# A hybrid diffusion block on eight cores: input rows by channel instead of transposes, squares on VectorE, and four modulation sums moved behind early jobs

## The chip, the cores and the metric

One program runs on all 8 cores of one Trainium2 chip; the cores compute different parts of one output and share nothing while they run. The time of a run is the device time of the slowest core, in microseconds (us). A profile is of the slowest core of one execution. PE is the matmul engine (TensorE; PEld are its weight loads), DVE is VectorE, ACT is ScalarE, POOL is GpSimd, SP is SyncE, which here only issues DMAs. TensorE's granted clock is given as a share of its full 2.4 GHz.

## The reference

One layer on 1024 latent tokens and 256 context tokens of 1024 channels, in float32:

```python
sh_m, sc_m, gt_m, sh_f, sc_f, gt_f = split(silu(c) @ ada_w + ada_b, 6)     # context: the same with c_ctx
h  = rmsnorm(x,   g_mix_pre) * (1 + sc_m) + sh_m
hc = rmsnorm(ctx, g_mix_pre) * (1 + csc_m) + csh_m
p, pc = h @ w_in, hc @ w_in
y_hy  = hyena(p[:, :768], filters made by a small network)      # two gated long convolutions over 1024 tokens
y_na  = neighbourhood_attention(q, k, v of p, k and v of pc)    # 8 x 16 neighbours and all context tokens
y_lru = rg_lru(p[:, 2304:], pc[:, 2304:], both directions)      # scan that begins in the context
y = concat(y_hy, y_na, y_lru) @ w_out
x = x + gt_m * rmsnorm(y, g_mix_post)
h = rmsnorm(x, g_ffn_pre) * (1 + sc_f) + sh_f
out = x + gt_f * rmsnorm((silu(h @ w_g) * (h @ w_u)) @ w_down, g_ffn_post)
```

`rmsnorm(x, g)` divides each token's row by the root of the mean of its squares and multiplies by `g`.

## The kernel before

Every core computes the features of the recurrence and of two of the three Hyena parts for all 1280 tokens (r0, r1, h0, h1), as it needs whole sequences there, and the rest (v, g, k, q, h2) only for its own 384 local rows, of which 128 are its own tokens. Float32 products are made of three passes: each operand is split into a high part and a remainder (`ha_hi`, `ha_lo` for all tokens, `hw_hi`, `hw_lo` for the local rows, `w_hi`, `w_lo` for the weights). ScalarE makes the high parts, GpSimd and VectorE the remainders.

Each engine's program is written by hand in order, and semaphores (`wait_ge`, `then_inc`) join them. Nothing reorders it: what stands behind a waiting instruction waits as well, also in the DMA queues, of which SyncE's carries nearly all loads. The stages of TensorE's program are these.

1. *Filter taps and spectra.* From 0 to 50 the taps of the filters, then eight spectra (`spectrum(n)`: three times eight matmuls of 512 columns, alternately in PSUM banks 0/1 and 2/3). ScalarE copies one half of each (`spectrum_copy`), VectorE adds and subtracts (`spectrum_out`, lines 1426 and 1427), SyncE stores the result (`spectrum_store`). The semaphore `kv_rd` counts the spectra that VectorE has read, and `ks_out` the stores.
2. *Input, between the spectra.* Ten tiles of 128 tokens: 0 and 1 are the context, 2 to 5 the first 512 tokens, 6 to 9 the last 512. ScalarE squares and sums each row (`mean_square`, line 771; the semaphore `x_sq`), VectorE and ScalarE make the root of the sums (`rx`, line 865), ScalarE scales the rows (`normalise`). TensorE transposes them to channels (`turn_input(G, half)`, line 2003; `TURNS` are the three groups of tiles and `half` four of the eight blocks of channels). VectorE applies the modulation as it reads PSUM (`modulate`), ScalarE makes the high part (`input_heads`, line 846) and GpSimd and VectorE the remainder. `mod_sums` and `mod_columns` make the scale and shift columns `amix` and `mod` of this modulation from `ada_w`; `amix_ok` says that they are there. `lam_series` (lines 1387 to 1399) is a series of small VectorE operations for the recurrence.
3. *Jobs.* A job is one feature on one piece of the tokens (`lat_job`, line 2077; the order is written by `schedule()`). PSUM banks 0 and 1 alternate; `ljob` counts jobs that are done, `lfree` those that are evicted. Jobs 0 to 5 are r0 and r1 on thirds of the tokens, 6 to 13 the four Hyena features on halves. Before jobs 3 and 4 the local rows, loaded by token, are transposed (`turn_window`, `WIN_TURN_BEFORE`). After jobs 7 to 10 TensorE computes the gates of the recurrence (`lru_gates`, line 2093), whose work on ScalarE (`lru_decay`, lines 919 and 933) and VectorE (`lru_conv`, line 1494; `lru_input`, lines 1510 and 1511) runs beside the jobs. The weights of feature `fi` come by `lat_raw(fi)` (line 596) into one of two slots.
4. *Window jobs with the long convolution.* Between the jobs of the local rows lie the forward and inverse transforms of the convolution and 16 modulation jobs (`mod_sum`, line 2154): the columns of the later scale, shift and gate vectors, 256 columns of `ada_w` each. A modulation job needs 1 MB of weights, two halves of 512 KB (`mod_weights`, buffers `lada`, two slots), and eight matmuls; ScalarE copies its four rows and sends them to `lrows` (`mod_out`). `MODS_AFTER` says behind which features they stand; a feature on the local rows and on the context gets its number twice.
5. *Attention and output projection* (351 to 406), with `xown`, the own tokens, and the weights `in_w_out` (the copy of line 1058), *and the feed-forward part* (406 to 511).

ScalarE's other steps named below are `window_heads` (line 971, high parts of the local rows, before its work on jobs 3 and 5), `lat_split` (line 898), `lat_out` (line 905). GpSimd's are `lat_rest(fi)`, the remainders of weights, and `window_rests` (line 1217), four remainders of the local rows each, before and behind `lat_rest(2)`. SyncE's order behind the spectra is:

```python
            sp.wait_ge(kjob, RAD)
            sp.dma_start(xin_w[:], x_win...).then_inc(xw_ld, 16)      # the local rows, by token
            for r in range(2):
                sp.wait_ge(ks_out[r], 256)                            # all spectra are stored
            ... 16 loads of 64 x 64, in_lru_wa and in_lru_wi          # line 668
            for fi in range(2, len(SEQ_FEATS) + 3):
                lat_raw(fi)
```

Of the kernel before, what the change touches and what calls it, by code (L numbers as in the profile page):

```python
# [21 lines left out]
ALU = mybir.AluOpType  # L22
# [3 lines left out]
P = 128  # L26
D = 1024
# [45 lines left out]
MOD = -1  # L73
THIRDS = ((0, 448), (448, 896), (896, ALL))
# [3 lines left out]
def schedule():  # L78
# [5 lines left out]
    mods = iter(range(MODS))  # L84
# [7 lines left out]
    for feat in WIN_FEATS:  # L92
# [7 lines left out]
        else:  # L100
# [12 lines left out]
MODS_AFTER = {("v", 1): 1, ("v", 2): 1, ("h2", 0): 1, ("k", 0): 1, ("h2", 1): 1, ("k", 1): 1, ("q", 0): 1,  # L113
              ("k", 2): 1, ("q", 1): 1, ("k", 3): 1}
# [4 lines left out]
MOD_JOB = [j for j, job in enumerate(JOBS) if job[0] == MOD]  # L119
# [5 lines left out]
WIN_TURN_BEFORE = {3: 0, 4: 1}  # L125
# [107 lines left out]

def program(nc, A, out):
    ctx = ExitStack()
    with ctx:
# [32 lines left out]
        xin_w = at("xin_w", P_LRU, [3, D])  # L269
        sq_w = at("sq_w", P_LRU + 12288, [D])  # L270
# [34 lines left out]
        late_tiles = [at("late0", H_ + 30720, [2, ALL]), at("late1", H_ + 71680, [2, ALL])]  # L305

        def xin_all(n):

            return late_tiles[n - 8][:, :, 6 * P:10 * P] if n >= 8 else xin[n % 6][:].rearrange("p (a c) -> p a c", a=2)

        def xin_cols(n, k):

            return xin_all(n)[:, k // 4, (k % 4) * P:(k % 4 + 1) * P]

        xstat = [at(f"xstat{r}", a, [D]) for r, a in enumerate((S_ + 32768, S_ + 36864, H_ + 12288))]
# [21 lines left out]
        lada = [[at(f"lada{r}{h}", H_ + 5120 * (4 + 2 * r + h) + 1024, [KT // 2, MOD_W]) for h in range(2)] for r in range(2)]  # L337
        larow = at("larow", H_ + 40960 + 5120 * 6 + 1024, [2, MOD_W])
# [37 lines left out]
        def small(name, shape):  # L376
# [68 lines left out]
        xw_ld, xw_tp, xw_mod, xw_hi, xw_lo = [sem("xw_" + n) for n in ("ld", "tp", "mod", "hi", "lo")]  # L445
# [3 lines left out]
        late_ld = [sem("late_ld0"), sem("late_ld1")]  # L449
# [11 lines left out]
            sem(n) for n in ("wp_hi", "wp_lo", "wp_lop", "na_hi", "h2_hi", "h2_lo")]  # L461

# [99 lines left out]
        def _(sp):  # L562
# [51 lines left out]
            def x_dma(n):  # L614

                src, t = TILES[n]
                landed = late_ld[n - 8] if n >= 8 else x_ld[n % 6]
                sp.dma_start(xin_all(n), src[t * P:(t + 1) * P, :].rearrange("p (a c) -> p a c", a=2)).then_inc(landed, 16)
# [42 lines left out]
            sp.dma_start(xin_w[:], x_win.rearrange("(t p) c -> p t c", p=P)).then_inc(xw_ld, 16)  # L661
# [13 lines left out]
            for fi in range(2, len(SEQ_FEATS) + 3):  # L675
                lat_raw(fi)
# [3 lines left out]
            def mod_weights(n):  # L680

                if n >= 2:
                    sp.wait_ge(ljob, MOD_JOB[n - 2] + 1)
# [10 lines left out]
            mod_weights(0)  # L694
            mod_weights(1)
# [59 lines left out]
        def _(act):  # L755
# [4 lines left out]
            squares = [0]  # L760

            def mean_square(n):

                if squares[0]:
                    act.wait_ge(x_sq, squares[0])
                squares[0] += 1
                if n < 6:
                    act.wait_ge(x_ld[n], 16)
                else:
                    act.wait_ge(xs_ld[n % 3], 16 * (n // 3 - 1))  # L770
                act.activation(xstat[n % 3][:], xin[n][:] if n < 6 else xstat[n % 3][:], ACT.Square, accum_out=ssq[:, n:n + 1]).then_inc(x_sq, 1)
# [61 lines left out]
            def normalise(n):  # L833

                if n >= 8:
# [23 lines left out]
            for n in range(5):  # L859
                mean_square(n)  # L860
# [1518 lines left out]
```

## Time and profile before

| | |
|---|---|
| median of three runs | 514.73 us (511.54, 514.73, 524.26) |
| profiled execution: time | 513.0 us |
| its span, slowest core (5) | 511.2 us |
| spans of the other cores | 499.4 to 510.7 us |
| mean granted clock, all cores | 0.954 to 0.969 |
| busy TensorE | 447.7 us (88%), weight loads 354.8 |
| busy VectorE | 398.9 us (78%) |
| busy ScalarE | 262.8 us (51%) |
| busy GpSimd | 155.6 us (30%) |
| moved by DMA | 107.8 MB, 211 GB/s on average |
| chain that ended last | TensorE 53%, VectorE 17%, DMA 16%, SyncE's queue 6%, issue 4%, ScalarE 3% |

The time of an execution is its slowest core's span with some 2 us around it. The chain follows the work that ended last back to the start, at each step to what let it go; its shares are of the span.

### The profile page before, as it was taken

To read this page: it belongs to the slowest core of one execution; us is meant where nothing else is said; L and a number is where in the kernel's file an instruction comes from. 1 tells how busy PE (TensorE), PEld (TensorE's weight loads), DVE (VectorE), ACT (ScalarE), POOL (GpSimd) and SP (SyncE) were. 2 spreads that over 40 slices of the span, in tenths; PEclk is the share of its full clock that TensorE was granted. 3 is DMA by queue.
4 is the path that set the end of the run, shared out by engine and by line. 5 is a ranking of instruction groups with operands and counts; after the bars stand their busy time and mean duration, and the time that the engine had idled before them with its cause. 6 is when DMAs were issued, how large, how long until landed. Compare 5 with 4: busy or idle time off the path is not lost.

```text
span 511.2 us, 6746 instructions; the slowest of 8 cores (499.4 to 511.2 us)
## 1 busy us (share of the span) xinstructions
PE 447.7 (88%) x2546; PEld 354.8 (69%) x2546; DVE 398.9 (78%) x539; ACT 262.8 (51%) x391; POOL 155.6 (30%) x90
## 2 busy tenths in 40 slices
PE   3488949999899999999949899889699399998994
PEld 0344547888798556898838788679577388877773
DVE  3799074888339589799998966997746869999996
ACT  2252596674422997723213113123588477776772
POOL 0067133756048030220100010005526044542641
PEclk9999969999899999999979899989989699999998
DMA  7999865654411111097997998966969989999941
GB/s 188 297 326 292 283 177 154 198 152 118 141 33 41 43 41 42 1 244 230 265 255 207 267 291 262 257 199 172 337 203 337 302 312 295 317 300 324 320 172 41
DMA packets 77323, 107.82 MB, mean 211 GB/s; under 512 B 4955, under 2 KB 51657, under 8 KB 77163
## 3 DMA queue, kind: packets, MB, share of 16 engines
q1 hardware_dynamic: 76035, 103.48, 67.3%
q10 hardware_dynamic: 1256, 3.91, 2.5%
q8 instruction: 20, 0.33, 0.2%
q14 instruction: 12, 0.10, 0.1%
HBM read 102.58 MB, written 4.73 MB: 210 GB/s over the span
## 4 chain that ended last, share of the span: by engine, by line
PE 53%; DVE 17%; DMA 16%; SPq 6%; issue 4%; ACT 3%; DVEq 0%; ACTq 0%
PE ps L2077 16%; DVE wb_lo L504 13%; PE ps L2080 7%; DMA raw<-in_ktab 5%; PE ps L2255 5%; DMA lada<-in_ada_w 4%; PE ps L2093 3%; SPq L577 3%; PE ps L2154 3%; PE ps L1935 3%; PE ps L2120 2%; DMA wb<-in_w_out 2%; PE ps L1948 2%; PE ps L2062 2%; PE ps L1955 2%
## 5 line engine op out<-in xcount | busy, mean ns | idle before, releaser
L504 DVE TENSOR_TENSOR wb_lo<-wb,wb_hi 128x1024 fp32r<-128x1024 f32 (+1 forms) x57 | 91.9, 1668 | 4.0 <-ACT wb_hi L1058 3.9
L504 POOL TENSOR_TENSOR wb_lo<-wb,wb_hi 128x1024 fp32r<-128x1024 f32 (+1 forms) x23 | 57.6, 2505 | 79.7 <-ACT wb_hi L1058 79.7
L1058 ACT ACTIVATE wb_hi<-wb 128x1024 fp32r<-128x1024 f32 (+1 forms) x80 | 73.0, 986 | 10.6 <-PE ps L2255 5.1
L2077 PE MATMUL ps<-ha_hi,w_hi 128*128 128x512 f32 (+3 forms) x176 | 62.5, 366 | 4.9 <-ACT kT L905 2.8
L1175 POOL TENSOR_TENSOR w_lo<-raw,w_hi 128x1024 fp32r<-128x1024 f32 x10 | 25.8, 2578 | 128.0 <-ACT w_hi L898 128.0
L2077 PE MATMUL ps<-ha_lo,w_hi 128*128 128x512 f32 (+3 forms) x176 | 61.0, 357 | 0.0
L2077 PEld LDWEIGHTS ps<-ha_hi,w_hi 128*128 128x128 f32 x176 | 35.6, 202 | 14.3 <-issue 4.9
L2077 PEld LDWEIGHTS ps<-ha_lo,w_hi 128*128 128x128 f32 x176 | 35.8, 204 | 3.0
L2255 PE MATMUL ps<-wb_hi,h2T_hi 128*128 128x512 f32 (+1 forms) x96 | 36.6, 387 | 0.0
L2255 PE MATMUL ps<-wb_hi,h2T_lo 128*128 128x512 f32 (+1 forms) x96 | 36.1, 382 | 0.0
L2080 PE MATMUL ps<-ha_hi,w_lo 128*128 128x512 f32 (+3 forms) x176 | 35.3, 343 | 0.0
L2080 PEld LDWEIGHTS ps<-ha_hi,w_lo 128*128 128x128 f32 x176 | 29.5, 192 | 3.0
L1573 DVE TENSOR_TENSOR fx<-fx 128x512 f32<-128x512 f32 x50 | 30.5, 684 | 0.3
L1182 POOL TENSOR_TENSOR w_lo<-raw,w_hi 128x1024 fp32r<-128x1024 f32 x8 | 19.1, 2390 | 36.9 <-ACT w_hi L800 36.9
L2154 PE MATMUL ps<-lada,silp 128*32 128x256 f32 x256 | 18.0, 400 | 9.7 <-DMA lada<-in_ada_w 9.7
L898 ACT ACTIVATE w_hi<-raw 128x1024 fp32r<-128x1024 f32 x14 | 14.7, 1053 | 20.4 <-DMA raw<-in_w_in 15.1
L2255 PE MATMUL ps<-wb_lo,h2T_hi 128*128 128x512 f32 (+1 forms) x96 | 22.8, 376 | 1.5 <-DVE wb_lo L504 1.4
L1426 DVE TENSOR_TENSOR kev<-ktmp,ps 128x512 f32<-128x512 f32 x8 | 5.5, 688 | 23.5 <-ACT ktmp L853 23.5
L1198 POOL TENSOR_TENSOR eo_lo<-eo,eo_hi 128x1024 fp32r<-128x1024 f32 x6 | 15.1, 2546 | 28.7 <-DVE kmax L1325 28.7
L2077 PE MATMUL ps<-hw_hi,w_hi 128*128 128x384 f32 x64 | 23.4, 366 | 0.0
L2077 PE MATMUL ps<-hw_lo,w_hi 128*128 128x384 f32 x64 | 22.4, 351 | 0.0
L2255 PEld LDWEIGHTS ps<-wb_hi,h2T_lo 128*128 128x128 f32 x96 | 18.6, 194 | 3.6 <-DVE h2T_lo L1860 0.4
(288 smaller groups left out, 1052.4 us busy)
## 6 DMA issues: line engine op xcount, KB each, us to landing
wb<-in_ffn_w_gu SPq DMA_DIRECT2D x10, 2048.0 KB, 14.2
lada<-in_ada_w SPq DMA_DIRECT2D x32, 512.0 KB, 8.7
raw<-in_w_in SPq DMA_DIRECT2D x22, 512.0 KB, 8.0
wb<-in_ffn_w_down SPq DMA_DIRECT2D x5, 2048.0 KB, 12.6
ada<-in_ada_w SPq DMA_DIRECT2D x4, 2048.0 KB, 23.0
raw<-in_ktab SPq DMA_DIRECT2D x8, 512.0 KB, 9.0
spec<-kev SPq DMA_DIRECT2D x32, 128.0 KB, 2.2
kf<-spec SPq DMA_DIRECT2D x16, 256.0 KB, 7.6
```

The lines of the kernel that those rows point to most:

```text
L504: engine.tensor_tensor(piece(i, p, wb_lo), piece(i, p, wb), piece(i, p, wb_hi).bitcast(F32), ALU.subtract).then_inc(signal, 1)
L577: sp.dma_start(ada0[q][:], ada[:, :, q * HALF:(q + 1) * HALF]).then_inc(ada_ld[q], 16)
L1058: act.activation(piece(i, p, wb_hi), piece(i, p, wb), ACT.Copy).then_inc(wp_hi, 1)
L1175: pool.tensor_tensor(w_lo[:, b, :], raw[:, fi % 2, :], w_hi[:, b, :].bitcast(F32), ALU.subtract).then_inc(llo, 1)
L1182: pool.tensor_tensor(w_lo[:, n % 2, :], raw[:, n % 2, :], w_hi[:, n % 2, :].bitcast(F32), ALU.subtract).then_inc(klo, 1)
L1573: link.mark(dve.tensor_tensor(rows(out), rows(a), rows(b), op))
L1935: pe.matmul(bank(k), w_hi[:, x, k * P:(k + 1) * P], eo_hi[:, k, r, :], start=i < 2, stop=False)
L2077: pe.matmul(dst, w_hi[:, b, k * P:(k + 1) * P], x[:, k, a:z], start=k == 0 and n == 0, stop=False)
L2080: ins = pe.matmul(dst, w_lo[:, b, k * P:(k + 1) * P], hi[:, k, a:z], start=False, stop=k == KT - 1)
L2093: ins = pe.matmul(ps[ee, 2 + g * 3 + part, 0:w_], l_w[ee, g * 4 + d * 2 + c, :], l_u[c][ee, o0:o0 + w_], start=True, stop=True)
L2154: ins = pe.matmul(ps[32 * (k % 4):32 * (k % 4) + 32, j % 2, 0:MOD_W], silp[:, k, :], lada[n % 2][k // 4][:, k % 4, :], start=k < 4, stop=k ...
L2255: ins = pe.matmul(ps[:, banks[b], 0:width], left(k)[x], chunk(i, ring)[:, k, b * width:(b + 1) * width], start=first and k == lo == x == 0 ...
```

## The change

*Squares.* The squares of tiles 0 to 5 go to VectorE (one `tensor_tensor_reduce` of 1024 columns each); four of them stand before `spectrum_out(0)`. ScalarE keeps tiles 6 to 9.

*The last 512 tokens by channel.* The host passes them transposed as well (`xt_last`), and one 2 MB DMA puts them into `xm`. The factors `rx` of the four tiles are spread over the partitions by four small matmuls (`across`, bank 5), VectorE multiplies by them with a broadcast (`normalise_last`, twice), and ScalarE modulates with eight Identity activations in `input_heads(2, half)`. `turn_input(2, 0)` and `turn_input(2, 1)`, and the scaling of these tiles by ScalarE, are gone.

*The local rows by channel.* `xt_win` comes by channel into `xmw`; the rows by token are loaded earlier and only for their squares. `window_across` (three small matmuls, bank 7) stands before job 3; VectorE multiplies and modulates. `turn_window` and the three scalings are gone.

*Order in the head.* `mod_sums(2)` stands inside `spectrum(0)`, `mod_sums(3)` before `mod_columns(0)`; `turn_input(0, 1)` and `turn_input(1, 0)` stand next to each other; `lam_series` moves behind the last `modulate`. `window_heads` moves from jobs 3 and 5 to jobs 7 and 9 on ScalarE, `window_rests` behind `lat_rest(4)` and `lat_rest(5)` on GpSimd.

*Four modulation sums early.* The first four modulation jobs run as `early_sum` behind jobs 2 to 5, in banks 2 and 3, which are not those of the jobs. Their weights have three slots of 512 KB (`early`); the eight loads stand in SyncE's queue behind the 16 loads of line 668, the first three before `lat_raw(2)`. ScalarE copies the rows (`early_out`) before its work on the next job. `MODS_AFTER` loses ("v", 1) and ("k", 3), two jobs each; the other twelve keep their places.

```diff
+EARLY = 4
+EARLY_AFTER = {2: 0, 3: 1, 4: 2, 5: 3}
-    mods = iter(range(MODS))
+    mods = iter(range(EARLY, MODS))
-MODS_AFTER = {("v", 1): 1, ("v", 2): 1, ("h2", 0): 1, ("k", 0): 1, ("h2", 1): 1, ("k", 1): 1, ("q", 0): 1,
-              ("k", 2): 1, ("q", 1): 1, ("k", 3): 1}
+MODS_AFTER = {("v", 2): 1, ("h2", 0): 1, ("k", 0): 1, ("h2", 1): 1, ("k", 1): 1, ("q", 0): 1, ("k", 2): 1, ("q", 1): 1}
-WIN_TURN_BEFORE = {3: 0, 4: 1}
+WINDOW_ROOTS_BEFORE = 3
...
+        early = [at(f"early{r}", 65536 + 4096 * r, [KT // 2, MOD_W]) for r in range(3)]
...
             spectrum_store(0)
+            k_raw(4)
+            sp.wait_ge(x_sq, 4)
             sp.wait_ge(ada_mm, 4)
-            x_dma(8)
-            k_raw(4)
-            sp.wait_ge(x_sq, 10)
-            x_dma(9)
+            sp.dma_start(xm[:, :, 6 * P:10 * P], A["xt_last"]).then_inc(xt_ld, 16)
             spectrum_store(1)
...
-            sp.wait_ge(x_tp, KT)
-            x_dma(6)
-            x_dma(7)
             spectrum_store(4)
+            sp.wait_ge(x_tp, 2 * KT)
+            sp.dma_start(xin_w[:], x_win.rearrange("(t p) c -> p t c", p=P)).then_inc(xw_ld, 16)
...
             sp.wait_ge(kjob, RAD)
-            sp.dma_start(xin_w[:], x_win.rearrange("(t p) c -> p t c", p=P)).then_inc(xw_ld, 16)
+            sp.wait_ge(xt_ld, 16)
+            sp.dma_start(xmw[:], A["xt_win"]).then_inc(xt_ld, 16)
...
-            for fi in range(2, len(SEQ_FEATS) + 3):
+            def early_weights(c):
+
+                if c >= 3:
+                    sp.wait_ge(ada_mm, 5 + (c - 3) // 2)
+                n, h = c // 2, c % 2
+                c0 = 2 * D + n * MOD_W
+                sp.dma_start(early[c % 3][:], ada[:, 4 * h:4 * h + 4, c0:c0 + MOD_W]).then_inc(early_ld[c % 3], 16)
+
+            for c in range(3):
+                early_weights(c)
+            lat_raw(2)
+            lat_raw(3)
+            for c in range(3, 2 * EARLY):
+                early_weights(c)
+            for fi in range(4, len(SEQ_FEATS) + 3):
                 lat_raw(fi)
...
             def input_heads(G, half):
 
                 a, z = TURNS[G]
+                if G == 2:
+                    act.wait_ge(x_by, half + 1)
+                    for k in range(4 * half, 4 * half + 4):
+                        x = xm[:, k, a * P:z * P]
+                        act.activation(x, x, ACT.Identity, scale=amix[:, k, 0:1], bias=mod[:, k, 0:1]).then_inc(x_mod2, 1)
...
-                if j == 3:
+                if j - 1 in EARLY_AFTER:
+                    early_out(EARLY_AFTER[j - 1])
+                if j == 7:
                     window_heads(0)
-                if j == 5:
+                if j == 9:
                     window_heads(1)
...
+            for fi in (2, 3, 4):
+                lat_rest(fi)
             window_rests(0)
-            lat_rest(2)
+            lat_rest(5)
             window_rests(1)
...
+            def mean_square(n):
+
+                dve.wait_ge(x_ld[n], 16)
+                x = xin[n][:]
+                link(dve.tensor_tensor_reduce(out=squares[:], in0=x, in1=x, scale=1.0, scalar=0.0, op0=ALU.mult, op1=ALU.add,
+                                              accum_out=ssq[:, n:n + 1]))
+
+            def normalise_last(half):
+
+                dve.wait_ge(xt_ld, 16)
+                dve.wait_ge(xw_rb, 1)
+                x = xm[:, 4 * half:4 * half + 4, 6 * P:10 * P]
+                dve.tensor_tensor(x, x, ps[:, 5, :].unsqueeze(1).broadcast_to([P, 4, 4 * P]), ALU.mult).then_inc(x_by, 1)
+
+            for n in range(4):
+                mean_square(n)
             spectrum_out(0)
-            lam_series()
-            dve.wait_ge(x_sq, 10)
+            for n in range(4, 6):
+                mean_square(n)
+            dve.wait_ge(x_sq, 4)
...
+            spectrum_out(5)
+            normalise_last(0)
+            normalise_last(1)
+            spectrum_out(6)
+            modulate(2, 0)
+            spectrum_out(7)
             modulate(2, 1)
+            lam_series()
...
+            def across(bank, rx_, tiles):
+
+                for n, t in enumerate(tiles):
+                    ins = pe.matmul(ps[:, bank, n * P:(n + 1) * P], rx_[:, t:t + 1].broadcast_to([P, P]), ident[:], start=True, stop=True)
+                ins.then_inc(xw_rb, 1)
...
             spectrum(0)
+            mod_sums(3)
             mod_columns(0)
             mod_columns(1)
-            mod_sums(2)
             norm_columns()
-            mod_sums(3)
             spectrum(1)
...
-            for n in range(5):
-                turn_input(n // 2, n % 2)
-                spectrum(3 + n)
-            turn_input(2, 1)
...
+            turn_input(0, 0)
+            spectrum(3)
+            turn_input(0, 1)
+            turn_input(1, 0)
+            spectrum(4)
+            turn_input(1, 1)
+            spectrum(5)
+            pe.wait_ge(x_mod, 2 * KT)
+            across(5, rx, range(6, 10))
+            spectrum(6)
+            spectrum(7)
...
+            def early_sum(n):
+
+                if n >= 2:
+                    pe.wait_ge(arow_ok, 3 + n)
+                for k in range(KT):
+                    c = 2 * n + k // 4
+                    pe.wait_ge(early_ld[c % 3], 16 * (c // 3 + 2))
+                    ins = pe.matmul(ps[32 * (k % 4):32 * (k % 4) + 32, 2 + n % 2, 0:MOD_W], silp[:, k, :], early[c % 3][:, k % 4, :],
+                                    start=k < 4, stop=k >= 4)
+                ins.then_inc(ada_mm, 1)
...
-                    if j in WIN_TURN_BEFORE:
-                        turn_window(WIN_TURN_BEFORE[j])
+                    if j == WINDOW_ROOTS_BEFORE:
+                        window_across()
...
+                    if j in EARLY_AFTER:
+                        early_sum(EARLY_AFTER[j])
```

## Rows read from the trace of the kernel before

**Rows 1.** Stretch, length, busy (instructions) PE, PEld, DVE, ACT, POOL, clock, DMA, GB/s.

```profile
50.70:73.70 23.00, 16.10 (x96) 11.15 (x96) 8.05 (x31) 16.52 (x29) 4.73 (x2) 0.87 0.79 236
132.30:154.70 22.40, 22.39 (x121) 21.31 (x122) 8.70 (x15) 7.72 (x15) 6.33 (x5) 0.92 0.22 54
154.70:217.10 62.40, 62.40 (x291) 42.26 (x291) 51.77 (x40) 47.47 (x58) 17.17 (x8) 1.00 0.14 34
251.00:297.00 46.00, 37.33 (x297) 31.41 (x298) 43.50 (x78) 9.73 (x19) 0.00 (x0) 0.89 0.89 254
```

**Rows 2.** Timeline (start, us, engine, line; in brackets idle before and releaser), ScalarE, TensorE, VectorE.

```profile
63.90 1.04 ACT L771 ACTIVATE xstat<-xin 128x1024 f32<-128x1024 f32 x1
70.29 3.58 PE L1990 MATMUL ps<-selc,arow 128*128 128x2 f32 x16 [6.90 <-ACT arow L814]
71.78 1.28 ACT L865 ACT_TABLE_LOAD   x1
166.44 1.28 ACT L919 ACT_TABLE_LOAD   x1 [8.46 <-PE ps L2093]
...
356.65 0.82 DVE L1793 CUSTOM_DVE_ANT_0 pr<-ps,tb 128x640 f32<-128x640 f32 x1 [3.13 <-PE ps L2201]
```

**Rows 3.** SyncE's issues in order of time; DMA view of these (last: us to landing).

```profile
41.85 4.31 SPq L618 DMA_DIRECT2D xin<-in_x  x4
...
xin<-in_x SPq DMA_DIRECT2D x3, 512.0 KB, 18.2
```

**Rows 4.** Timeline of TensorE, spectra and first jobs.

```profile
102.96 1.91 PE L2003 MATMUL ps<-ident,xin 128*128 128x128 f32 x16
104.62 2.09 PE L1935 MATMUL ps<-eo_hi,w_hi 128*128 128x512 f32 x8
109.22 1.98 PE L1955 MATMUL ps<-eo_hi,w_lo 128*128 128x512 f32 x8
120.48 0.47 PE L2077 MATMUL ps<-ha_hi,w_hi 128*128 128x448 f32 x1 [0.32 <-DVEq L1428]
132.31 0.47 PE L2077 MATMUL ps<-ha_hi,w_hi 128*128 128x448 f32 x1 [1.83 <-DVE p_xr L1475]
132.89 0.57 PE L2077 MATMUL ps<-ha_hi,w_hi 128*128 128x448 f32 x1
```

**Rows 5.** SyncE's issues in order of time, behind the spectra.

```profile
126.09 4.90 SPq L668 DMA_DIRECT2D l_w<-in_lru_wa  x8
136.03 1.19 SPq L596 DMA_DIRECT2D raw<-in_w_in  x2
```

**Rows 6.** DMA view, issued in 137 to 150, 150 to 160 and 221 to 224.

```profile
raw<-in_w_in SPq DMA_DIRECT2D x1, 512.0 KB, 7.1
...
raw<-in_w_in SPq DMA_DIRECT2D x1, 512.0 KB, 5.2
...
lada<-in_ada_w SPq DMA_DIRECT2D x1, 512.0 KB, 13.4
```

**Rows 7.** Timeline of ScalarE and VectorE in the recurrence.

```profile
145.67 1.76 ACT L971 ACTIVATE hw_hi<-xmw 128x384 fp32r<-128x384 f32 x4
155.04 7.91 DVE L1494 SCALAR_TENSOR_TENSOR l_u<-p_xr,colB,l_u 128x254 f32<-128x254 f32 x6
165.92 5.11 DVE L1494 SCALAR_TENSOR_TENSOR l_u<-p_xr,colB,l_u 128x254 f32<-128x254 f32 x6
178.41 3.52 DVE L1511 SCALAR_TENSOR_TENSOR l_i<-l_a,l_i 128x1280 f32<-128x1280 f32 x1
212.26 1.49 DVE L1510 SCALAR_TENSOR_TENSOR l_i<-l_i,l_u 128x1280 f32<-128x1280 f32 x1 [2.82 <-ACT l_r L933]
```

**Rows 8.** Timeline of VectorE and ScalarE, long convolution to output projection.

```profile
280.66 1.23 DVE L1697 TENSOR_TENSOR w_lo<-raw,w_hi 128x1024 fp32r<-128x1024 f32 x1 [2.45 <-PE ps L2062]
332.68 1.06 ACT L898 ACTIVATE w_hi<-raw 128x1024 fp32r<-128x1024 f32 x1 [6.22 <-DMA raw<-in_w_in]
365.49 1.06 ACT L1058 ACTIVATE wb_hi<-wb 128x1024 fp32r<-128x1024 f32 x1 [3.11 <-DMA wb<-in_w_out]
```

More of the change, by code:

```diff
@@ L118 @@
 LAST = [max(j for j, job in enumerate(JOBS) if job[0] == fi) for fi in range(len(FEATS))]
-MOD_JOB = [j for j, job in enumerate(JOBS) if job[0] == MOD]
+MOD_JOB = {job[2]: j for j, job in enumerate(JOBS) if job[0] == MOD}
 SEQ_JOBS = FIRST[len(SEQ_FEATS)]
@@ L231, in host_tables, with by_channel @@
     }
+def by_channel(rows):
+    return np.ascontiguousarray(rows.T.reshape(KT, P, len(rows)).transpose(1, 0, 2))
 def program(nc, A, out):
@@ L868, in _ @@
             act.wait_ge(x_r, 1)
-            for n in range(4):
+            for n in range(3):
                 normalise(n)
@@ L872, in _ @@
             k_head(4)
+            for n in range(3, 6):
+                normalise(n)
             input_heads(0, 0)
-            normalise(4)
-            normalise(5)
             spectrum_copy(3)
@@ L1203, in _ @@
             k_rest(4)
-            for n in range(3):
-                input_rests(n // 2, n % 2)
-                k_rest(5 + n)
+            input_rests(0, 0)
+            k_rest(5)
+            input_rests(0, 1)
+            k_rest(6)
+            input_rests(1, 0)
+            k_rest(7)
             input_rests(1, 1)
@@ L1240, in late_columns @@
                 pool.nop().then_inc(late_ok, 1)
-            for fi in SPLIT[3:]:
+            for fi in SPLIT[6:]:
                 if fi not in DVE_RESTS:
@@ L1411, in modulate @@
                 ks = range(4 * half, 4 * half + 4)
-                for k in ks:
+                for k in ks if G < 2 else ():
                     dve.wait_ge(x_tp, KT * G + k + 1)
@@ L1445, in _ @@
             spectrum_out(2)
-            for n in range(5):
-                modulate(n // 2, n % 2)
-                spectrum_out(3 + n)
+            modulate(0, 0)
+            spectrum_out(3)
+            modulate(0, 1)
+            modulate(1, 0)
+            spectrum_out(4)
+            modulate(1, 1)
+            spectrum_out(5)
[4 more added lines that the diff above has]
+            spectrum_out(7)
             modulate(2, 1)
+            lam_series()
             for r in range(2):
@@ L1556, in short_conv @@
                 dve.wait_ge(lfree[1], 4 + c)
+                if c == 2:
+                    for r in range(2):
+                        dve.wait_ge(row_mv[r], 8 * EARLY)
                 x, y = p_hy[:, c, :], conv[c // 2][:, c % 2, :]
@@ L2034, in _, with window_across @@
             spectrum(2)
[L2035 to L2050 removed]
+            turn_input(0, 0)
[9 more added lines that the diff above has]
+            spectrum(7)
+            def window_across():
+                pe.wait_ge(x_r, 2)
+                across(7, rx_w, range(3))
             def lat_job(j):
```

104 lines of the change are left out of this document (43 added, 61 removed).

## The prediction

> **What bounds the kernel now.** I read the spans of the cores first (499.4 to 511.2 us; the profile is of the slowest), then the chain that ended last, then the busy time by stage [rows 1], and only then single engines in order of time. The chain changes its engine from stage to stage, so what an edit is worth has to be read where it sits. In the head (50.7 to 73.7) TensorE waits 6.9 us for ScalarE and comes back at half clock (the 1.2 of its 1.2 and 2.4 GHz) [rows 2], while VectorE is busy for only 8.05 of 23 us [rows 1]. From 73.7 to the first feature job at 120.48 the spectra fill TensorE. Then the feature jobs do, with a gap before the third, which waits for an eviction on VectorE that itself waited for the local rows [rows 4]. From 154.7 to 217.1 TensorE is full, the DMA engines run at 0.14 of their time, and VectorE and ScalarE work the recurrence (51.77 and 47.47 of 62.4 us). From 212 to 348 VectorE carries the long convolution almost without a break (43.5 of 46 us from 251 to 297) and TensorE waits for weights beside it [rows 1, 8]. Behind that stands the feed-forward part, which I take to move along rigidly. All sums are made against this execution: span 511.2, time 513.0; the median of the three runs is 514.73, 1.7 more.
>
> **Head.** Six squares leave ScalarE, where each takes 1.04 us and an accumulator read [rows 2], and go to VectorE. Their price there is not in the trace in this shape; the nearest row, a reduce of 640 columns, takes 0.82 [rows 2], so 1024 columns cost about 1.3 (between 0.8, if most of that is fixed, and 2 if GpSimd gets in the way). It hardly matters: the tiles are issued from 41.85 to 46.2 and the last three land 18.2 us later [rows 3], so the sixth is there at about 64 and its square done at 65.3, whatever ran before. The root of the sums, which ScalarE starts at 71.78 with a table load of 1.28 [rows 2], starts at 65.5: 6.2 us earlier. TensorE's 6.9 us wait and the slow spectrum behind it go, since the third weight sum moves into the first spectrum and ScalarE copies its rows without the squares in front. That spectrum ends at about 71, but the modulation columns behind the root come at 71.8 (77.9 before): they are late next.
>
> **Spectra.** From there I walk the queues. A spectrum takes 5.7 or 6.6 us (104.62 to 111.2 is a long one), a turn of 16 transposes 1.9 and of 8 about 1 [rows 4]. The two turns of the last 512 tokens go. But the second and third turns now stand together, and the third waits for VectorE's modulation, which waits for the spectrum's copy: 1.6 us. Turn, spectrum, turn, 1.6, turn, spectrum, turn, spectrum, a row spread over the partitions (four small matmuls, 0.6) and two spectra end at 110.2. VectorE's two broadcast multiplies (2048 columns with a PSUM input; at the reduce's rate some 2.6 each) lie beside the sixth spectrum, and ScalarE's eight extra modulations beside the last. What sets the end is ScalarE's last copy behind four modulations and four heads: the first job can start at 114, not 120.48. **Gain 6.5** (3 if VectorE and GpSimd meet at each step, 10 if nothing but TensorE counts). The modulation is the function Identity, which no row shows. A table load costs 1.28, and two of these before the last copy would take 2.6 from the gain. Behind the root's load the squares' engine went through all its copies with no further load until 166.44 [rows 2], so I take none. The Trainium skill (ScalarE: Activation LUTs, Table sets: the hidden batching unit) says that cheap functions such as identity lie in every set, so by it none is loaded; by its rule the sum stays.
>
> **Jobs 0 to 5 and the early sums.** Before, from the start of the first job to that of job 6: 34.2 us (120.48 to 154.7). That holds the 1.83 us wait, a slow third job (0.57 us a matmul at half clock, [rows 4]), and two turns of the window of 1.3 each. These go, as the local rows by token now land long before, and those by channel land while jobs 0 and 1 run. The series for the recurrence (27 small operations on VectorE) moves to just before the first eviction; that would hold the third job by 1 to 2 us. Added are four sums of eight matmuls of 256 columns, 1.0 us each (eight of 512 take 1.98, [rows 4]). Alone this gives 32. But SyncE's queue decides: the early weights stand behind the wait for all spectrum stores and behind sixteen small loads, which take 9.9 us to issue (two groups of eight, 4.90 for the first), where two feature loads stand now, issued from 136.03, that is 15.6 after the first job's start [rows 5]. Two chunks are needed for one sum. In that place a chunk lands 6.3 to 7.1 after its issue [rows 6], so the second is there 22.7 after the first job's start, while TensorE is ready at about 15.5. **It waits some 7 to 8 us in front of job 3**, which also hides the series, and it comes back at half clock: 1.7 us. The fourth, sixth and eighth chunks are let go only by the sum before them, for want of slots, and land 5 to 6 later against a job of 4.2 and half a sum: about 1.2 each for two of them. Together 44.5 instead of 34.2: **loss 10.3**, so job 6 starts 3.8 later. The same queue holds the next feature loads, which have time.
>
> **Recurrence.** The window's heads move here from a place where ScalarE was idle: 1.76 us in front of the first decay and 1.76 behind the second [rows 7]. ScalarE has a gap of 2.55 in between, so VectorE gets its first input 1.8 later and the last 1.1 later. The window's eight remainders on GpSimd move beside VectorE's recurrence. What four of them cost there: the same six operations took 7.91 beside four remainders and 5.11 without, 2.8 us [rows 7]; eight cost 5.6 (0 to 7.9). Part of it fits into VectorE's waits of 1.4 and 2.82. Its last input then starts at 219 instead of 212.26: **6.8 later**, 3.8 of it from before. A row says more: one operation of 1280 columns took 3.52 beside a GpSimd operation, and its like takes 1.49 [rows 7]. The Trainium skill (GPSIMD Engine Reference, Key points) says that GpSimd shares its SBUF interfaces with VectorE and contends with instructions that have two SBUF inputs. The trace agrees. If each remainder stopped VectorE for its whole time, these eight would cost 7.9, and the end would be 2.3 worse; the row with the overlap is the nearer one, so I keep 5.6.
>
> **Long convolution and end.** Two sums fewer in front of the forward transforms bring TensorE from 5.4 late to 3.3 late there. VectorE is 6.8 late, but loses its wait of 2.45 for TensorE [rows 8] and the one behind it, and at the inverse both are 3.3 late. The other weight loads keep their places relative to their jobs, so the stalls of the middle stay. Behind the inverse two more sums go, and with them the order in which a weight copy of ScalarE, held 6.22 by DMA, stood in front of the eviction that the third last pair of jobs needs [rows 8]: TensorE's jobs end 5.5 earlier against VectorE. The output weights are asked for when they end, and the first copy of them waits for landing at 365.49 [rows 8]; VectorE has 2.5 us of slack to the scores. So 3.3 late and 5.5 early: **2.2 us earlier from there on**, and the feed-forward part keeps it (if its weight loads decide there, nothing is kept). Sum: -6.5 + 10.3 + 3.0 - 3.5 - 5.5 = -2.2. That is 510.8 for this execution, and **512.5 on the scale of the median**.
>
> **Rivals.** *Early weights in time.* If the first two chunks land as TensorE reaches them, or the sums fit between, the wait, the half clock and the later waits, 11.5 us, don't come: 501. For it speaks an almost empty DMA queue; against it the sixteen issues in front, which nothing shortens. A head that gains its full 10 ends at about the same number (504 to 509). *Slower: three slots are too few.* If a chunk takes not 5 but the 10 to 13 us of a loaded queue [rows 6], each of three sums waits 5 to 8 more: 12.5 from 16 on, 525 to 530. It decides from a landing of about 9 us in this stretch; a DMA share of 0.22 in the stage of these jobs speaks against it [rows 1]. *The head gains nothing*, since the squares stand behind each other on VectorE and the store of the first spectrum waits for them: the first job at 120, 6 us lost from the sum, 518.5. That is the change not doing what it says; the landings speak half for it.
>
> **How the numbers follow.** Forecast 0.56, early weights in time or a larger head 0.20, head without gain 0.13, slots too few 0.11. About 2% is what a measurement of this kernel tells from no change, so faster means below 504.4 and slower above 525.0: 0.19, 0.70 and 0.11. The range 500 to 521 holds the forecast with the bounds of its terms (head 3 to 10, contention 0 to 7.9, waits of the sums 5 to 11), the first rival and the third.
>
> **What would show it.** Right: the root of the sums near 65.5; the first job near 114; TensorE idle 6 us or more in front of the fourth job, ended by DMA of the early weights, and at half clock behind it; job 6 near 158; VectorE's second product of the recurrence longer than 1.49 more often than now; the copy of the output weights near 363. Wrong: no wait there, or waits of 5 us at all four sums; a first job after 118; or a feed-forward part that waits for its DMA.

## The result and the profile after

The kernel became slower, by some 1.8%. The median of six runs is 524.22 us against 511.18 us before, and the ratio of the comparable runs is 1.0176 (95% interval 1.0105 to 1.0247); a second comparison gave 1.0195 (1.012 to 1.027). The forecast was 512.5, 2.2 us down and so in effect no change. In some executions of either kernel cores ran at a lower granted clock and the time was longer by some per cent; these are left out of the ratios and of the times called comparable below, and such cores out of the rows marked * of the table. The profile below is of a comparable execution of the changed kernel (520.4 us, span 518.6 on core 1).

First the spans, then the changed kernel's stages (columns as in [rows 1]: head, turns and spectra, jobs 0 to 5, recurrence, window).

```profile
core 0: 510.6 us, clock 0.963
core 1: 518.6 us, clock 0.961
...
core 4: 507.3 us, clock 0.966
```

```profile
50.70:70.26 19.56, 18.79 (x107) 13.94 (x106) 14.93 (x23) 12.26 (x20) 6.52 (x3) 1.00 0.77 226
70.26:119.12 48.86, 38.64 (x182) 31.11 (x182) 31.89 (x40) 26.98 (x42) 25.51 (x16) 0.93 0.64 195
119.12:165.75 46.63, 38.68 (x214) 31.81 (x214) 19.20 (x46) 10.23 (x20) 6.30 (x4) 0.85 0.58 173
165.75:228.79 63.04, 62.48 (x292) 42.01 (x288) 49.93 (x37) 48.84 (x63) 28.13 (x12) 1.00 0.09 28
262.00:308.00 46.00, 39.71 (x340) 33.38 (x338) 45.35 (x80) 10.92 (x21) 0.00 (x0) 0.99 0.79 226
```

The head is now full and ends 11 us earlier, but in the next two stages TensorE is busy for only 38.6 of 48.9 and 38.7 of 46.6 us. The chain of waits names two of the reasons (start, length, what it was spent on): the landing of a spectrum's store and that of the early weights.

```profile
69.43 12.78 DMA spec<-kev
84.43 3.65 PE ps L2053 x16
...
134.94 8.99 DMA early<-in_ada_w
```

In order of time, VectorE and TensorE around the first two holes (third turn, and first job), with one product each of the first and of the second job:

```profile
82.30 0.69 DVE L1446 TENSOR_TENSOR kev<-ktmp,ps 128x512 f32<-128x512 f32 x1 [3.98 <-DMA spec<-kev]
...
84.43 3.65 PE L2053 MATMUL ps<-ident,xin 128*128 128x128 f32 x16 [5.86 <-DVE xm L1434]
...
119.12 0.47 PE L2132 MATMUL ps<-ha_hi,w_hi 128*128 128x448 f32 x1 [4.36 <-DVEq L1448]
119.66 0.58 PE L2132 MATMUL ps<-ha_hi,w_hi 128*128 128x448 f32 x1
...
125.66 0.36 PE L2132 MATMUL ps<-ha_hi,w_hi 128*128 128x448 f32 x1
```

SyncE's issues and the landings (last number) show what the first hole waits for: the 2 MB load of the last 512 tokens is issued at 65.58, just ahead of the second spectrum's store, in one queue with it.

```profile
65.58 0.64 SPq L644 DMA_DIRECT2D xm<-in_xt_last  x1
67.45 2.76 SPq L630 DMA_DIRECT2D spec<-kev  x4
...
xm<-in_xt_last SPq DMA_DIRECT2D x1, 2048.0 KB, 13.3
raw<-in_ktab SPq DMA_DIRECT2D x1, 512.0 KB, 6.8
spec<-kev SPq DMA_DIRECT2D x3, 128.0 KB, 11.9
```

The store's pieces land 11.9 us after their issue (median). VectorE may not overwrite their buffer before, so the fourth spectrum's output, the modulation behind it and the third turn wait: 5.86 us on TensorE. The second hole is the last copy on ScalarE behind four modulations and four heads, as forecast. Behind it the first job starts at a granted clock of 0.57 (119.12 to 122.64, most of it at the lower level of 1.2 GHz), and its products take up to 0.58 us instead of 0.36. The third hole is the early weights (TensorE, then SyncE):

```profile
141.89 1.08 PE L2225 MATMUL ps<-early,silp 128*32 128x256 f32 x8 [6.34 <-DMA early<-in_ada_w]
143.97 1.08 PE L2225 MATMUL ps<-early,silp 128*32 128x256 f32 x8 [1.00 <-DMA early<-in_ada_w]
...
159.82 0.64 PE L2225 MATMUL ps<-early,silp 128*32 128x256 f32 x8 [0.61 <-DMA early<-in_ada_w]
```

```profile
123.75 4.92 SPq L671 DMA_DIRECT2D l_w<-in_lru_wa  x8
128.71 5.57 SPq L671 DMA_DIRECT2D l_w<-in_lru_wi  x8
134.32 1.67 SPq L684 DMA_DIRECT2D early<-in_ada_w  x3
```

The table shows where the time went, from the starts of the same instructions in order of time on all eight cores. Each column is the median over the cores of one stage. "To first turn" begins with the span, "jobs 0-5" ends where job 6 starts, "recurrence" where the last input product of the recurrence ends; "window" runs from there to the inverse transform, "behind" from the inverse transform to the first product of the output projection. The last two columns are spans, of the median core and of the slowest. In the rows marked * cores 4 to 7, 2 to 5 and 0 to 5 count. The rows "changed" to "rows by channel alone" are from one chip, "heads back" to "five edits of order" from another, the last two from a third.

| kernel | to first turn | to job 0 | jobs 0-5 | recurrence | window | behind | end | median | slowest |
|---|---|---|---|---|---|---|---|---|---|
| before | 81.2 | 39.2 | 33.5 | 64.2 | 77.7 | 84.5 | 127.9 | 508.5 | 511.2 |
| changed | 71.3 | 46.5 | 42.5 | 68.2 | 72.9 | 83.9 | 127.5 | 513.0 | 518.6 |
| load later * | 72.2 | 42.7 | 42.4 | 68.2 | 72.3 | 83.9 | 127.5 | 509.1 | 513.5 |
| early weights first | 70.4 | 48.0 | 37.1 | 68.2 | 72.9 | 83.5 | 127.7 | 508.4 | 511.5 |
| rows by channel alone | 72.5 | 44.3 | 30.5 | 68.1 | 76.8 | 83.8 | 128.0 | 505.1 | 508.5 |
| heads back | 71.6 | 46.9 | 30.3 | 65.2 | 77.4 | 82.1 | 127.8 | 500.9 | 508.5 |
| before, twelve sums | 79.4 | 39.2 | 32.2 | 64.2 | 71.0 | 83.5 | 127.9 | 497.8 | 500.3 |
| five edits of order | 72.1 | 38.2 | 29.1 | 68.3 | 75.3 | 82.2 | 127.7 | 493.2 | 498.6 |
| series moved * | 71.8 | 38.2 | 29.8 | 65.2 | 75.6 | 83.8 | 127.8 | 492.6 | 502.8 |
| early sums again * | 71.0 | 38.2 | 38.0 | 65.6 | 71.0 | 84.3 | 127.5 | 495.1 | 499.7 |

The cores differ most in jobs 0 to 5 of the changed kernel: 39.8 to 46.6 us, by how late the early weights land and let job 3 start (32.1 to 34.7 before). The metric takes the slowest core, so the span grows by 7.4 where the median core loses 4.5.

### The profile page after: what moved, and what is told of

It is laid out like the page before. It is cut to its first block, busy times and chain, and to the rows that moved or that the text cites. A ratio compares the mean times of both kernels' runs of the same rounds, so it can differ in the third digit from the quotient of the medians.

```text
span 525.2 us, 6653 instructions; the slowest of 8 cores (507.8 to 525.2 us)
## 1 busy us (share of the span) xinstructions
PE 460.3 (88%) x2504; PEld 360.6 (69%) x2504; DVE 410.9 (78%) x545; ACT 255.5 (49%) x382; POOL 168.1 (32%) x90
## 4 chain that ended last, share of the span: by engine, by line
DVE 39%; PE 32%; SPq 10%; issue 8%; DMA 7%; ACT 3%; DVEq 0%; ACTq 0%
DVE wb_lo L509 12%; PE ps L2132 8%; DVE fx L1622 5%; PE ps L2324 4%; PE ps L2148 4%; PE ps L2135 4%; DMA xin<-in_x 3%; DMA spec<-kev 3%; SPq L582 3%; SPq L609 2%; SPq L671 2%; DVE fx L1694 2%; DMA early<-in_ada_w 1%; DVE conv L1610 1%; PE ps L1984 1%
## 5 line engine op out<-in xcount | busy, mean ns | idle before, releaser
L1190 POOL TENSOR_TENSOR w_lo<-raw,w_hi 128x1024 fp32r<-128x1024 f32 x10 | 29.2, 2918 | 152.0 <-ACT w_hi L904 151.9
L2132 PE MATMUL ps<-ha_hi,w_hi 128*128 128x512 f32 (+3 forms) x176 | 64.6, 381 | 3.5 <-DVEq L1448 3.5
L2132 PE MATMUL ps<-ha_lo,w_hi 128*128 128x512 f32 (+3 forms) x176 | 62.9, 371 | 0.0
L2132 PEld LDWEIGHTS ps<-ha_hi,w_hi 128*128 128x128 f32 x176 | 37.2, 211 | 14.2 <-issue 6.3
L2132 PEld LDWEIGHTS ps<-ha_lo,w_hi 128*128 128x128 f32 x176 | 37.3, 212 | 3.1
L2135 PE MATMUL ps<-ha_hi,w_lo 128*128 128x512 f32 (+3 forms) x176 | 38.0, 363 | 0.0
L2135 PEld LDWEIGHTS ps<-ha_hi,w_lo 128*128 128x128 f32 x176 | 32.0, 206 | 3.1
L1197 POOL TENSOR_TENSOR w_lo<-raw,w_hi 128x1024 fp32r<-128x1024 f32 x8 | 19.4, 2424 | 37.1 <-ACT w_hi L809 37.1
L2148 PE MATMUL ps<-l_u,l_w 64*64 64x512 f32 (+1 forms) x96 | 21.9, 613 | 0.0
L2324 PEld LDWEIGHTS ps<-wb_hi,h2T_hi 128*128 128x128 f32 x96 | 18.9, 196 | 3.5 <-issue 0.3
L2324 PEld LDWEIGHTS ps<-wb_lo,h2T_hi 128*128 128x128 f32 x96 | 16.9, 188 | 5.6 <-DVE wb_lo L509 2.7
## 6 DMA issues: line engine op xcount, KB each, us to landing
wb<-in_ffn_w_down SPq DMA_DIRECT2D x5, 2048.0 KB, 10.5
spec<-kev SPq DMA_DIRECT2D x32, 128.0 KB, 1.9
```

The lines of the kernel that those rows point to most:

```text
L1190: pool.tensor_tensor(w_lo[:, b, :], raw[:, fi % 2, :], w_hi[:, b, :].bitcast(F32), ALU.subtract).then_inc(llo, 1)
L1197: pool.tensor_tensor(w_lo[:, n % 2, :], raw[:, n % 2, :], w_hi[:, n % 2, :].bitcast(F32), ALU.subtract).then_inc(klo, 1)
L2132: pe.matmul(dst, w_hi[:, b, k * P:(k + 1) * P], x[:, k, a:z], start=k == 0 and n == 0, stop=False)
L2135: ins = pe.matmul(dst, w_lo[:, b, k * P:(k + 1) * P], hi[:, k, a:z], start=False, stop=k == KT - 1)
L2148: ins = pe.matmul(ps[ee, 2 + g * 3 + part, 0:w_], l_w[ee, g * 4 + d * 2 + c, :], l_u[c][ee, o0:o0 + w_], start=True, stop=True)
L2324: ins = pe.matmul(ps[:, banks[b], 0:width], left(k)[x], chunk(i, ring)[:, k, b * width:(b + 1) * width], start=first and k == lo == x == 0 ...
```

## The experiments

**The changed kernel again.** No edit. 

> The changed kernel once more, for a profile of its own. Theory: three waits carry the loss. VectorE waits about 5 us in front of the fourth spectrum's output for the store of the second one, which was queued behind the 2 MB load of the last 512 tokens, and TensorE stands about 6 us in the third turn for it; TensorE waits 5 to 7 us in front of the fourth job for the early weights; the window stage then runs at VectorE's pace, so that TensorE's earlier end brings nothing. First job near 118 to 119, job 6 43 to 45 behind it, time 516 to 522. Rival: the wait in the third turn belongs to a disturbed execution; then the first job starts at about 114 and the time is near 512.

Measured: 520.42 in the profiled execution, 1.0195 (1.012 to 1.027). The wait of the third turn is there on cores 1, 5, 6 and 7 (first turn to job 0: 48.3 to 49.1) and partly or not at all on the other four (42.7 to 44.7). First job at 119.1 and job 6 46.6 behind it on the slowest core. The rival falls.

Which cores wait goes with how soon the store is issued behind the load. On cores 1, 5, 6 and 7 that is 1.3 to 1.9 us; the last piece lands at 80.6 to 82.2, and VectorE waits 3.3 to 4.4 us for it. On cores 3 and 4 it is 3.6 us; the last piece lands at 76.7, and nothing waits. On cores 0 and 2 it is 2.5 us, with a wait of 1.2 and none. In the five profiles with the load in this place, 40 cores in all, the 23 cores with less than 2 us wait without exception, the eight with 2.8 us or more never, and of the nine at 2.5 us five do.

**The 2 MB load later.**

```diff
-            sp.dma_start(xm[:, :, 6 * P:10 * P], A["xt_last"]).then_inc(xt_ld, 16)
             spectrum_store(1)
...
             k_raw(7)
+            sp.dma_start(xm[:, :, 6 * P:10 * P], A["xt_last"]).then_inc(xt_ld, 16)
```

> The 2 MB load of the last 512 tokens is issued behind the fourth spectrum's store instead of ahead of the second's; nothing else changes. Theory (stores queue behind the load): VectorE's wait of about 5 us for the store and TensorE's 6 us in the third turn go, the first job starts 5 to 6.5 us earlier, near 113, and the whole is 5 to 6.5 us shorter, 510 to 515. Rival (the load shares the DMA engines wherever it stands, or the last tokens then come too late for VectorE's multiply): the wait only moves, the first job stays at 117 to 119 and the time within 2 us.

Measured: the stage up to job 0 takes 42.7 (cores 5 to 7 42.7 to 42.8, core 4 44.3) instead of 48.3 to 49.1 on the cores that waited. On core 7 the same store lands after 2.9 us and TensorE's wait is the forecast one:

```profile
spec<-kev SPq DMA_DIRECT2D x3, 128.0 KB, 2.9
```

```profile
79.82 1.94 PE L2053 MATMUL ps<-ident,xin 128*128 128x128 f32 x16 [1.92 <-DVE xm L1434]
```

On none of the eight cores does VectorE wait for this store, nor on any of the 32 cores of the four later profiles with the load in the new place. So the wait of the third turn is the store's landing behind the load. Whether the store stands behind the load in its queue or shares the DMA engines with it, no run separates. Of six runs (515.96 to 548.99) one is comparable: 515.96, against 520.42 and 521.78 of the changed kernel on that chip. That is the way that was forecast, just above its 510 to 515, and too little for a verdict.

**Early weights first.** The first three early loads go ahead of the sixteen gate weight loads, which are cut in two.

```diff
+            for c in range(3):
+                early_weights(c)
+            gate_weights(0)
             lat_raw(2)
             lat_raw(3)
+            for c in range(3, 5):
+                early_weights(c)
+            gate_weights(1)
```

> SyncE issues the first three early weight chunks ahead of the sixteen gate weight loads, half of which then stand ahead of and half behind the next feature loads. Theory (the issue order makes the wait): TensorE has no wait of over 1 us in front of job 3 and no slow clock behind it, from the first job to job 6 36 to 38 us instead of about 43.5, and the whole is 5 to 7 us shorter. Rival (VectorE's series and multiplications, or the later chunks for want of slots, stand right behind that wait): from the first job to job 6 still 41 or more and less than 2 us gained.

Measured: jobs 0 to 5 35.0 to 39.9, median 37.1, 5.4 less; the profiled execution, the one comparable run of four, took 513.35. In front of job 3 no wait is left on core 1 and 0.27 on core 2 (0.56 at most, core 6); what stays is a later chunk, of the second sum, with 2.37 on core 2 and 2.92 at most (core 4):

```profile
136.46 0.64 PE L2232 MATMUL ps<-early,silp 128*32 128x256 f32 x8 [0.27 <-DMA early<-in_ada_w]
...
145.76 0.64 PE L2232 MATMUL ps<-early,silp 128*32 128x256 f32 x8 [2.37 <-DMA early<-in_ada_w]
```

The order of issue makes the first wait: that half of the forecast mechanism holds. The three slots do not make the later one. On core 2 the first sum gives the slot back at 137.14, but SyncE is busy with other loads until 136.75 anyway, and on core 4 no slot is waited for; what takes the time is the landing, 8.6 and 9.0 us after issue.

**Rows by channel alone.** `EARLY = 0`, `MODS_AFTER` as before. 

> All 16 sums at their old places, no early sum; squares, rows by channel and the order of the head as changed. Theory (the early sums cost the 9 us in jobs 0 to 5 and win nothing later, as VectorE carries the window stage): job 6 starts near 150 instead of 162.5 and the end keeps 9 to 12 of it: 503 to 508, faster than before by about 1%. Rival (the prediction's sum: two sums ahead of the transforms and two behind the inverse are worth 3.5 and 5.5): job 6 near 150, but 9 us given back behind it: 511 to 515.

Measured: 510.34 in the profiled execution; the ratio is 1.0143 (0.9941 to 1.0344), too wide for a verdict, and the 503 to 508 of the forecast did not come. By stages, jobs 0 to 5 take 30.5, 12.0 less than with the early sums, and the window takes 3.9 more: the early sums cost 8 us net on the median core (513.0 to 505.1). The rival expected 9 to be given back.

**The kernel before with twelve sums.** The list of places of the change, sums 12 to 15 left out (the late columns lack them). 

> The kernel before with the changed list of places: the two sums at the second v feature and the two at the fourth k feature are left out altogether, and the last four vectors' sums with them, so the late columns are incomplete. Theory (VectorE carries the window stage): four times 1.07 us of TensorE leave, but from the first forward transform to the inverse at most 2 us are won and from the inverse to the first product at most 1.5, as medians over the cores: 57 to 60.7 and 83 to 85 us, spans 3 to 4 shorter at most. Rival (the prediction): 3.5 ahead of the inverse and 5.5 behind it, 9 in all, spans near 500 in the median of the cores.

Measured: ratio 0.983 (0.9748 to 0.9912). My theory missed here: the window is 6.7 shorter, not 2; behind the inverse it is 1.0. The waits of TensorE in the window (waited for, us in all, times, longest) say what was won; three fences for the kernel before (225 to 300), the changed one (240 to 310) and this one (220 to 300):

```profile
PE ps L2154 <- DMA lada<-in_ada_w: 8.7, 2, 6.4
```

```profile
PE ps L2209 <- DMA lada<-in_ada_w: 4.7, 4, 2.2
```

```profile
PE ps L2154 <- DMA lada<-in_ada_w: 0.9, 1, 0.9
```

Only two of the four sums, and with them 2 MB of weights (18 loads of 512 KB instead of 21 to 23), leave the window; the other two leave the stage behind. In a stretch in which the DMA engines are busy for 0.89 of the time [rows 1], the other sums' weights then come in time more often: over the cores TensorE's waits for weights fall from 4.5 to 10.3 us (median 8.9) to 0 to 5.2 (median 2.4). That is 6.5 for a window 6.7 shorter, while TensorE's own two sums are 2.1. It is the loads that were worth something there.

**Heads back.** On top of the rows by channel alone, `window_heads` at jobs 3 and 5, `window_rests` around `lat_rest(2)`. 

> As the run with the channel rows alone, with the window's high parts on ScalarE at jobs 3 and 5 and the remainders on GpSimd around the third weight remainder, as before. Theory (moved beside the recurrence they cost it 4 us, by the contention of GpSimd with VectorE and 1.8 us of ScalarE in front of the first decay): recurrence 64.2 instead of 68.1, jobs 0 to 5 unchanged near 30.5, spans 3 to 4 shorter than there. Rival (at jobs 3 and 5 ScalarE's evictions stand behind heads that wait for the local rows): recurrence 64.2, but jobs 0 to 5 at 33 to 35 and nothing won.

Measured: recurrence 65.2, 2.9 less (the forecast was 64.2), jobs 0 to 5 unchanged (30.3). The rival falls. The median span is 4.2 less, but the slowest is 508.5 in both runs, and the comparable time 510.35 against 510.34. The rows of the changed kernel show the price: the eight remainders on GpSimd (10.18 and 8.50), with one of the weights (3.53) between them, lie over VectorE's products, of which only those that start while GpSimd is idle take 1.49 (the others 2.00 to 3.58); here the product shown is back at 1.49.

```profile
193.25 10.18 POOL L1235 TENSOR_TENSOR hw_lo<-xmw,hw_hi 128x384 fp32r<-128x384 f32 x4
...
204.81 3.58 DVE L1558 TENSOR_TENSOR l_i<-l_i,l_r 128x1280 f32<-128x1280 f32 x1
```

```profile
189.33 1.49 DVE L1557 TENSOR_TENSOR l_i<-l_i,l_r 128x1280 f32<-128x1280 f32 x1
```

**Five edits of order.** Heads back and four more: the load later; two feature loads ahead of the gate weights; VectorE's series behind the eviction of job 2; and TensorE's wait for the last spectrum before job 2 instead of before job 0:

```diff
-            pe.wait_ge(kv_rd, 8)
+            pe.wait_ge(kv_rd, 7)
...
+                    if j == 2:
+                        pe.wait_ge(kv_rd, 8)
```

> Channel rows and VectorE squares kept, no early sums, and five edits of order: the 2 MB load behind the fourth store; TensorE waits for the seventh spectrum only before job 0 and for the eighth before job 2; VectorE's series behind the eviction of job 2; the window's heads and remainders at their old places; two feature loads ahead of the gate weights. Theory: first job at 106 to 112, no pause of 4.4 us and no half clock in front of it, job 6 29 to 31 behind it, recurrence 64.2, the rest as with the channel rows alone: 490 to 500, faster than before by 2 to 4%. Rival (VectorE's queue or the landing of the local rows holds jobs 2 to 4, so that what is won in front is lost there): job 6 at 145 or later and 500 to 506.

Measured: 500.42 and 502.12 in the comparable runs, against seven runs of the kernel before on that chip from 508.05 to 514.19; the forecast of 490 to 500 is just missed. TensorE goes from the last spectrum into job 0 with no hole and no slow matmul (the first job takes 4.86 us, in the changed kernel 6.5 to 7.1):

```profile
109.91 1.98 PE L1997 MATMUL ps<-eo_hi,w_lo 128*128 128x512 f32 x8
111.72 0.36 PE L2125 MATMUL ps<-ha_hi,w_hi 128*128 128x448 f32 x1
```

The recurrence is 68.3 again, not the 64.2 of the forecast. The reading is that TensorE is now ahead of VectorE, whose series stands in front of its multiplications; the next run moves it.

**Series moved** behind the eviction of job 0, with a repetition. 

> As the run with five edits of order, but VectorE's series for the recurrence stands behind the eviction of job 0, ahead of the roots of the local rows, instead of between the eviction of job 2 and the multiplication of the local rows. Theory (VectorE's queue sets when the recurrence starts; the series took 4.9 us there and VectorE idles 2.5 and 2.1 us a little earlier): first convolution 3 to 4.5 us earlier, from job 6 to the last input product 64.2 to 65.5 instead of 68.3, from job 0 to job 6 29 to 30, spans 3 to 4 shorter, 488 to 491 as median of the cores, 495 to 498 for the slowest. Rival (the roots then come too late and job 3 waits for them by as much): job 0 to job 6 31 to 33 and nothing won.

> The same kernel as the run that moved VectorE's series behind the eviction of job 0, again, for a profile and an interval. Theory (the channel rows pay once the queues are put right): 497 to 503 for the slowest core, 1.5 to 2.5% faster than the kernel before, with 65.2 from job 6 to the last input product and 38.2 from the first turn to job 0. Rival (the earlier run had favourable landings): 503 to 508, less than 1% faster.

Measured: recurrence 65.2, jobs 29.8, so the theory holds for the stages. The comparable runs took 501.17 and 502.06, on another chip no better than before this edit, and the forecast of 495 to 498 did not come; the window alone takes 72.4 to 83.3 on the four cores that count. The kernel before had no comparable run there. The repetition was on a chip on which the kernel before is slower too: 508.80 in its one comparable run against 514.74 to 520.14 in four, some 1.6% less; 65.8 and 39.2 in the two stages. All its times lie above the forecast 497 to 503, and the rival's 503 to 508 is not told apart from the slower chip.

**Early sums again.** Three slots of 1 MB, loaded ahead of the gate weights, sums behind jobs 3 to 6. 

> As the run before it, and four sums early again, with what the changed kernel lacked: three slots of 1 MB in memory that is free from the last spectrum on, three loads of 1 MB ahead of the gate weights, the sums behind jobs 3 to 6 instead of 2 to 5. Theory (early sums cost only TensorE's own 4.3 us if their weights are there, and win what the window stage showed): no wait of over 1 us in front of a sum, job 0 to job 6 32 to 34, and from the last input product to the first product of the output projection 3 to 6 us less, so that spans are the same to 3 us shorter than without them. Rival (3 MB behind the local rows land too late, or what is won in the window is less than the 4.3): a wait of 2 us or more in front of job 4, or spans 1 to 4 longer.

Measured: comparable runs 502.37 to 506.87. The window is at 71.0, 4.6 less, but jobs 0 to 5 take 38.0, 8.2 more and not the 32 to 34 of the forecast, as the loads, behind 2.5 MB of others, land 13.2 us after issue:

```profile
135.70 1.94 PE L2220 MATMUL ps<-early,silp 128*32 128x256 f32 x16 [3.76 <-DMA early<-in_ada_w]
```

The rival's wait came, and so did its longer spans, 495.1 against 492.6 on the median core; none of the comparable times is below those of the run before.

## Why the prediction was wrong

Two steps failed: the waits in the spectra, and the slack behind the inverse transform. Sums against the median core of the table, in the prediction's own steps:

- **Head and spectra, the first step that failed.** Forecast -6.5, measured -2.6 (120.4 to 117.8), on the slowest core -1.4. The front of it was right to 1.5 us: a square on VectorE 1.22 with 0.08 to read, forecast 1.3; the root of the sums at 65.35, forecast 65.5; the first turn at 70.3, forecast 71.8. So was the end, 4.36 us between last spectrum and first job, forecast 3.8. Between them I walked the queues of the four computing engines and not SyncE's, and so missed that the change puts 2 MB ahead of a store for whose landing VectorE waits. The third turn waited 5.86 instead of 1.6 on the slowest core, and the five edits of order show what that and the copy's order were worth: 38.2 instead of 46.5.
- **Jobs 0 to 5.** Forecast +10.3, measured +9.0, on the slowest core +12.4. The wait in front of job 3 was forecast as 7 to 8; it is 6.34 and 1.00 on the slowest core and 2.8 to 8.0 in sum over all of them. The second loads' waits of 1.2 each are 0.84 at most on any core. I took one core for all: the landing spread over the cores is what the metric pays. One term stood at nothing: the sum has a half clock behind the early weights' wait, but none behind the hole in front of the first job, which it forecast. On all eight cores that hole is 4.4 us and the first job takes 6.5 to 7.1 us, against 4.97 before.
- **Recurrence.** Forecast +3.0, measured +4.0; heads back gives 2.9 of it back. The Trainium skill (GPSIMD Engine Reference, Key points) says that GpSimd shares its SBUF interfaces with VectorE and contends with instructions that have two SBUF inputs; the trace agrees, with 3.58 for 1.49.
- **Window.** Forecast -3.5, measured -4.8, for another reason than the one given: not two sums less on TensorE, but 2 MB less in the queue. The waits for weights fall from 8.7 to 4.7 us on the slowest core, in the median of the cores from 8.9 to 1.9; waits for VectorE take part of it back (4.3 on the slowest core).
- **Behind the inverse, the second step that failed.** Forecast -5.5, measured -0.6 (-3.8 on the slowest core); leaving the two sums out of the kernel before is worth 1.0 there. VectorE works without a break from 329 to the scores, so that TensorE's earlier end is followed by a wait of 4.12 us for VectorE. VectorE's own wait of 3.13 for TensorE [rows 2], from which I took the slack, went, and its last operations in front of the scores got dearer instead (before, then changed, there with TensorE's first scores):

```profile
348.74 3.09 DVE L1772 TENSOR_TENSOR kl<-kT,kh 128x640 fp32r<-128x640 f32 x4 [0.24 <-DVE fx L1658]
351.94 0.91 DVE L1775 TENSOR_TENSOR ql<-qT,qh 128x128 fp32r<-128x128 f32 x4
```

```profile
360.05 3.83 DVE L1821 TENSOR_TENSOR kl<-kT,kh 128x640 fp32r<-128x640 f32 x4 [0.25 <-DVE fx L1707]
363.81 3.31 DVE L1824 TENSOR_TENSOR ql<-qT,qh 128x128 fp32r<-128x128 f32 x4
...
364.94 0.45 PE L2269 MATMUL ps<-kh,qh 64*128 64x384 f32 x2 [4.12 <-DVE ql L1824]
```

In the changed kernel four products of GpSimd (4.72 us from 362.04) lie beside them; on this core of the kernel before such products start at 354.22, behind them. No run moves these products alone. On core 4 of the kernel before the two took 3.84 and 3.31 already, and VectorE did not wait for the first scores. Three of its eight cores (0, 5 and 7) had that wait, 1.89 to 3.13 us: the slack I put into the sum was not there on the other five.

The modulation by Identity loaded no table, as the sum assumed. The forecast steps sum to -2.2; with -2.6, +9.0, +4.0, -4.8, -0.6 and -0.4 for the end they sum to +4.6, against 4.5 between the median spans. None of the three rivals tells what happened: the squares were in time, the early weights were not, and the waits for want of slots, 0.84 us a sum at most, stayed small. That the measured time lies between the numbers of two of them, 518.5 and 525, is chance. The forecast's own sign of being wrong, a first job after 118, came, at 119.1 on the slowest core. Open stays how much of the weight waits left in the window other moves of loads could take.

## What to carry to other kernels

An edit that moves a load moves it past every other transfer of its queue: list the stores and loads behind it and who waits for their landing, not only for their issue. A time of the slowest core is read on all cores, since a wait for a landing spreads over them. A hole costs more than its length where the clock is low behind it: here 1.5 us or more of the first job behind 4.4 us of waiting. And moving work from a stage pays by what ends the waits of that stage: here the weights' loads, not the matmuls.

## What the runs showed of the hardware

A store of 128 KB pieces, issued 1.9 us behind a load of 2 MB in its queue, landed 11.9 us after issue, and 2.9 where the load came later. Sixteen loads of 16 KB took SyncE 10.5 us to issue, three of 512 KB 1.67, but three of 1 MB 9.18 where 2.5 MB issued within the 5 us before were still landing (early sums again):

```profile
121.77 9.18 SPq L670 DMA_DIRECT2D early<-in_ada_w  x3
```
